# Quartered softmax reciprocals, and the convolution's carried columns moved from VectorE to one GpSimd operation

## The diff under test

The two carried columns of gate and value of a pair are added in one GpSimd operation on a view of both buffers, after VectorE has finished the value block; GpSimd's multiplication and ScalarE's tanh both wait for it (`g_carry`). VectorE's second shifted product now hands the PSUM bank back itself. The products for the next tile's carried columns (`carry`) are computed after the last activation instead of before it. The reciprocals of the softmax denominators of two heads, two operations of 256 columns, become four of 128, put in the order one at a time among the FFN's pieces.

```diff
@@ together()
-                later.extend([("rec", h - 1), ("rec", h), ("mix", h // 2)])
+                later.extend([("rec", (h // 2, n)) for n in range(4)] + [("mix", h // 2)])
@@ buffers
     VL = [f32(6656 + 512 * j, 512) for j in range(2)]
+    GAVL = f32(5632, 2048).rearrange("p (v j t) -> p j v t", v=2, j=2)
@@ GpSimd
                 elif what == "gated":
                     pool.wait_ge(v_empty, ENTRY0[i] + entries.index(("val", m)) + 1)
+                    pool.tensor_tensor(GAVL[:, m % 2, :, 0:2], GAVL[:, m % 2, :, 0:2], ZC[:].rearrange(
+                        "p (v g) t -> p g v t", v=2)[:, m], op=ALU.add).then_inc(g_carry, 1)
+                    pool.wait_ge(g_carry, NC * i + m + 1)
                     pool.tensor_tensor(VL[m % 2], GA[m % 2], VL[m % 2], op=ALU.mult).then_inc(g_mul, 1)
@@ ScalarE
                 elif what == "gated":
-                    act.wait_ge(v_empty, ENTRY0[i] + entries.index(("gate", m)) + 1)
+                    act.wait_ge(g_carry, NC * i + m + 1)
                     if m:
                         act.wait_ge(v_act, NC * i + m)
                     act.activation(TH, GA[m % 2], AF.Tanh, scale=0.5).then_inc(a_tanh, 1)
@@ VectorE, emptied()
                     own_wait()
-                    own(dve.scalar_tensor_tensor(A[:, 2:T], pp[:, 0:T - 2], vcol(V_CW + ch * 3), A[:, 2:T], op0=ALU.mult,
-                                                 op1=ALU.add))
-                    dve.tensor_tensor(A[:, 0:2], A[:, 0:2], ZC[:, ch, :], op=ALU.add).then_inc(v_empty, 1)
-                    if (kind, g) == ("val", NC - 1):
-                        carry()
+                    dve.scalar_tensor_tensor(A[:, 2:T], pp[:, 0:T - 2], vcol(V_CW + ch * 3), A[:, 2:T], op0=ALU.mult,
+                                             op1=ALU.add).then_inc(v_empty, 1)
@@ VectorE, carry()
-                dve.wait_ge(v_empty, e0 + entries.index(("val", NC - 1)) + 1)
@@ VectorE, "act"
                     dve.scalar_tensor_tensor(ACTT[:, m, :], TH, 1.0, VL[m % 2], op0=ALU.add,
                                              op1=ALU.mult).then_inc(v_act, 1)
+                    if m == NC - 1:
+                        carry()
@@ VectorE, "rec"
-                    x, z = 256 * (m % 2), 256 * (m % 2) + 256
-                    if m % 2 == 0:
-                        dve.wait_ge(a_end, 8 * a + m + 2)
+                    pair, n = m
+                    if n == 0:
+                        dve.wait_ge(a_end, 8 * a + 2 * pair + 2)
+                    x, z = 128 * n, 128 * n + 128
                     own(dve.reciprocal(DN[:, x:z], DN[:, x:z]))
```

More of the change, by code:

```diff
@@ L299, in build_program @@
         sem(n) for n in ("v_xadd", "v_ht", "v_xqd", "v_xod", "v_empty", "v_act", "v_own"))
-    g_add, g_sum, g_mul, g_sq, g_own = (sem(n) for n in ("g_add", "g_sum", "g_mul", "g_sq", "g_own"))
+    g_add, g_sum, g_carry, g_mul, g_sq, g_own = (
+        sem(n) for n in ("g_add", "g_sum", "g_carry", "g_mul", "g_sq", "g_own"))
     loads, first, kept = [], {}, {}
```

## The program it belongs to

```python
# attention: softmax over the selected keys and the own block
p = softmax(concat([s_sel, s_own]));  o = p_sel @ v_sel + p_own @ v_own
# FFN, D_FF = 2816
up = h @ w_up                                   # (B, S, 5632)
up = causal_depthwise_conv(up, conv_w, width=3) + conv_b
gate, val = up[..., :D_FF], up[..., D_FF:]
x = x + (silu(gate) * val) @ w_down
```

## Where the time went without the edit

| | |
|---|---|
| time, median of 3 (lowest to highest) | 2623.02 us (2619.48 to 2670.64) |
| profiled execution, its own time | 2614.35 us |
| its span, slowest core (all cores) | 2613.3 us (2596.6 to 2613.3) |
| granted TensorE clock, mean by core | 0.955 to 0.96 of full |
| busy: TensorE, VectorE, ScalarE, GpSimd | 87%, 57%, 55%, 33% of the span |
| L1408 and L1411, VectorE, 352 each | 746 and 748 ns each |
| L1450, VectorE, 176 | 683 ns each |
| L1169 and L1170, ScalarE, 352 each | 778 and 167 ns each |
| L1153, ScalarE, 128x1024 | 1023 ns each |
| L563, GpSimd, 176 | 1275 ns each |

### Its profile

One profiled execution on the slowest core, in us unless ns is written; L12 is line 12 of the kernel. 1 busy time (PEld: TensorE's weight loads), 2 busy tenths in 40 slices (PEclk: granted clock), 3 DMA queues, 4 the chain that ended last, 5 costly groups with the idle time before them and its releaser, 6 DMA issues.

```text
span 2613.3 us, 39870 instructions; the slowest of 8 cores (2596.6 to 2613.3 us)
## 1 busy us (share of the span) xinstructions
PE 2263.4 (87%) x10815; PEld 1023.0 (39%) x10815; DVE 1490.5 (57%) x2655; ACT 1446.5 (55%) x2498; POOL 854.4 (33%) x1081
## 2 busy tenths in 40 slices
PE   4658887798898989988899989999899998999799
PEld 1423333243343434443344434444344443444233
DVE  4455775357745677356665566455565455562384
ACT  3326553266535666266663677646777367783452
POOL 2343463224522254123432244221442222221042
PEclk9779999899999999999999999999999999999999
DMA  7847799843355233643346433364233642226234
GB/s 145 163 123 177 172 190 203 208 121 119 112 166 170 86 115 103 202 130 99 99 123 193 126 90 115 106 190 125 91 102 104 192 114 87 81 77 188 74 121 137
DMA packets 118628, 348.82 MB, mean 133 GB/s; under 512 B 15728, under 2 KB 21616, under 8 KB 117872
## 3 DMA queue, kind: packets, MB, share of 16 engines
q0 software_dynamic: 70496, 254.87, 35.3%
q1 hardware_dynamic: 47920, 91.39, 12.5%
HBM read 329.99 MB, written 48.76 MB: 145 GB/s over the span
## 4 chain that ended last, share of the span: by engine, by line
PE 55%; DVE 12%; issue 10%; DMA 10%; ACT 7%; POOL 6%; DVEq 0%; SPq 0%; ACTq 0%; POOLq 0%
PE dd L580 20%; PE dd L931 9%; PE dd L893 6%; DMA kept_d<-WR 6%; PE dd L873 6%; PE dd L705 4%; DVE SCR L1408 3%; PE dd L757 2%; POOL SCR L563 2%; DVE SCR L1464 2%; ACT PT L1153 2%; POOL SCR L515 1%; PE dd L660 1%; DVE SCR L1411 1%; DVE HT L1238 1%
## 5 line engine op out<-in xcount | busy, mean ns | idle before, releaser
L580 PE MATMUL dd<-HT,WR 128*128 128x512 bf16 (+1 forms) x3648 | 909.7, 386 | 79.3 <-DVE SCR L1413 66.2
L451 POOL DMA_DIRECT2D WR<-kept_d x448 | 249.5, 557 | 1015.8 <-PE dd L580 403.3
L580 PEld LDWEIGHTS dd<-HT,WR 128*128 128x128 bf16 x3648 | 353.7, 99 | 521.4 <-issue 155.4
L1153 ACT ACTIVATE PT<-dd 128x1024 bf16<-128x1024 f32 (+4 forms) x472 | 384.6, 827 | 190.2 <-PE dd L880 88.1
L1408 DVE SCALAR_TENSOR_TENSOR SCR<-dd,VEC,SCR 128x511 f32<-128x511 f32 x352 | 262.7, 746 | 252.2 <-ACT ZZ L1170 250.6
L563 POOL TENSOR_TENSOR SCR<-SCR 128x512 f32<-128x512 f32 x176 | 224.4, 1275 | 376.8 <-DVE SCR L1413 336.8
L931 PE MATMUL dd<-SCR,WR 128*128 128x512 bf16 x1408 | 327.5, 383 | 18.7 <-DMA WR<-w_dn 14.2
L1169 ACT ACTIVATE SCR<-dd,VEC 128x512 f32<-128x512 f32 x352 | 273.7, 778 | 108.2 <-PE dd L580 103.6
L873 PE MATMUL dd<-QTA,KR 80*128 80x512 bf16 x896 | 272.6, 387 | 44.8 <-ACT SCR L1153 24.2
L1411 DVE SCALAR_TENSOR_TENSOR SCR<-dd,VEC,SCR 128x510 f32<-128x510 f32 x352 | 263.3, 748 | 38.5 <-DVE SCR L1408 2.3
L1153 ACT ACTIVATE SCR<-dd 128x1024 bf16<-128x1024 f32 (+4 forms) x232 | 179.7, 775 | 69.1 <-PE dd L880 34.6
(11 more groups left out here) (134 smaller groups left out, 2810.6 us busy)
## 6 DMA issues: line engine op xcount, KB each, us to landing
WR<-kept_d POOLq DMA_DIRECT2D x252, 512.0 KB, 4.2
WR<-kept_d POOLq DMA_DIRECT2D x112, 352.0 KB, 4.0
XS<-xT SPq DMA_DIRECT2D x112, 256.0 KB, 5.4
WR<-kept_d POOLq DMA_DIRECT2D x84, 256.0 KB, 3.6
kept_d<-WR POOLq DMA_DIRECT2D x36, 512.0 KB, 8.6
XT<-xT SPq DMA_DIRECT2D x64, 256.0 KB, 5.8
yT<-OST SPq DMA_DIRECT2D x64, 256.0 KB, 5.3
WR<-w_up POOLq DMA_DIRECT2D x22, 512.0 KB, 8.9
```

The source lines that it names most:

```text
L451: pool.dma_start(out=w_slot(n), in_=loads[n][0]).then_inc(ld_w[n % SLOTS], 16)
L580: mm = pe.matmul(PSB[bank][:, 0:cols], wt[:, k, cc * 128:(cc + 1) * 128], src[:, k, 0:cols], start=(k == 0), stop=(k == KC - 1))
L1153: act.activation(PT3[m % 3][:, q0:end], DD[m % 2][:, q0:end], AF.Exp, scale=0.125).then_inc(a_pt, 1)
```

## Measured

Slower: a run takes 12.6% more time than it did.

The changed kernel takes 2946.4 us against 2623.0 us, about 323 us more: the ratio to the kernel before is 1.126, 95% interval 1.122 to 1.130. Ratios and profiles go by executions in which no die ran at a lower granted clock than the other; of the first experiment's four only two were such (2631.0 and 2632.8 us; the others took 2853.2 and 2870.7), and these two stand for it.

The account below looks back on a forecast made before the run. The prediction took TensorE as busiest in the FFN stretches, fed by ScalarE's and VectorE's fixed orders. Its terms, +37 + 92 - 15 = +114 us, gave 2737 us, 2640 to 2820 in 8 of 10 cases.

Parts of the forecast that it names:

- The stall itself: ScalarE's tanh, waiting for value block and GpSimd's columns, starts 2.1 us later; about 370 us over 176 pairs.
- how much of it reaches the end: Seven stretches with attention: 0.6 of 2.1 us comes through for each of 154 pairs, 92 us, an estimate.
- the sum would have come: Whole kernel: last stretch +37, stretches with attention +92, savings -15, together +114 us.
- The chain of operations that each pair must pass there: Last stretch: gate copy, products, activation, products, carry, tanh, about 5.9 us against 4.2; 22 pairs lose 37 us.
- The gain: FFN stretches: earlier bank hand-back and shorter reciprocals save about 15 of TensorE's 66.2 us of waits for PSUM banks.

Follow-up runs that it names:

- the first experiment: The changed kernel with GpSimd's one addition split in two, ScalarE's tanh waiting for the gate's columns alone: 2631.0 and 2632.8 us.

## Review

### Why the time rose by far more than predicted

The main cause: ScalarE's tanh of a pair (a gate block and a value block of the FFN), which had needed VectorE's gate block only, had to wait for the value block as well, since one GpSimd operation served both halves. ScalarE works in order, so the exponentials and copies behind that tanh stood still with it, and TensorE with them. That wait alone, put into the kernel before without anything else of the change, made it 1.111 times as long (1.105 to 1.116), of the 1.126 that the whole change cost; with the gate's columns added on GpSimd early and the tanh waiting for those alone, but all else of the change in place, the kernel took 2631.0 us, about 0.8 per cent more than the kernel before, which took 2611.3 us beside it.

Point by point:

- **The stall itself was predicted rightly.** From one pair of the timeline the prediction read 2.1 us for each of 176 pairs, about 370 us of new waiting of ScalarE ahead of the tanh. Measured: 192.5 us before and 562.9 us after, 370 us more. It is not luck of the sum: in each of the eight stretches (a stretch is the FFN of one tile of positions, in the first seven interleaved with the attention of the next) the wait grew by 1.9 to 2.2 us for a pair.
- **The step that failed is how much of it reaches the end.** For the seven stretches with attention the prediction let 0.6 of the 2.1 us through, 92 us in all, because TensorE's own work and a lookahead of two attention units were to hide the rest. The time for a pair grew by 1.14 us in the first of these stretches and by 2.82 and 2.75 us in the sixth and seventh, 2.0 us on average (14.0 / 7), which is 294 us over 7 x 21 periods. With 2.0 in place of 0.6 the sum would have come to about 330 us, and 323 were measured.
- **Where some was hidden.** In the first three stretches the wait grew by 1.98, 2.16 and 2.05 us for a pair and the time by 1.14, 1.36 and 1.56: a quarter to two fifths was hidden. In the fourth to the seventh stretch more came out than went in (2.13, 2.27, 2.82 and 2.75 us of time for 1.94, 2.06, 2.24 and 2.12 of wait). TensorE had been busy for 79% of the first stretch and 93% of the seventh (103.4 of 130.4 us and 162.7 of 174.2). The prediction had counted on TensorE's own work to hide the stall; among these seven stretches, less was hidden the fuller TensorE was. The exponentials behind the tanhs also become more from stretch to stretch (34 in the first, 110 in the seventh), and the two were not tried apart.
- **Why so little was hidden.** A delay is made good only where the delayed engine can catch up afterwards. Here the trace shows the engines in a ring: ScalarE's tanh waits for VectorE's value block, VectorE for ScalarE's copies, those for TensorE's matmuls, and TensorE, after two units, for the exponentials behind the tanh. In one stall of the seventh stretch TensorE ran on for 1.6 us after ScalarE had stopped (2500.65 to 2502.25) and then stood for 3.87 us; when the exponentials came, ScalarE in turn had to wait 1.54 us for TensorE before its next copy, shown here. That this ring is what kept the engines from catching up is argued from such stalls; only ScalarE's link of it, below, was changed in a run.

```profile
2509.86 0.78 ACT L1174 ACTIVATE SCR<-dd,VEC 128x512 f32<-128x512 f32 x1 [1.54 <-PE dd L585]
```

- **That it is the order on ScalarE in these stretches was shown by one run.** With the tanh put behind the exponentials of the next two pieces, and every wait and GpSimd's operation as in the change, the kernel took 2698.3 us, 1.032 times the kernel before (1.028 to 1.036). The stretches with most exponentials were back at their old pace (8.34 us for a pair, 8.30 before, 11.05 with the change); the last stretch, without any, stayed at 5.69 us. The Trainium skill (PSUM — Partial Sum Buffer, "Engine vs sequencer instructions") calls the queues of ScalarE, VectorE and GpSimdE "strict FIFO". The trace agrees: ScalarE ran nothing for 3.79 us ahead of the tanh of the stall above, and its next two exponentials stood too, though TensorE, which ran nothing from 2502.25 to 2506.13, had their scores done.
- **TensorE's clock fell too, for which the prediction had no term.** The granted clock of the sixth stretch was 0.98 of full before the change and 0.89 after it, and TensorE's busy time in that stretch rose from 152 to 173 us with nearly the same matmuls (715 and 725 in the two windows). These are the windows of the sixth stretch and of the last one, before and then after (length, then busy us and count of TensorE, its weight loads, VectorE, ScalarE and GpSimd, then granted clock, DMA share and GB/s):

```profile
1837.70:2005.60 167.90, 152.20 (x715) 67.84 (x714) 102.84 (x170) 127.85 (x209) 65.52 (x70) 0.98 0.31 96
...
2491.40:2572.10 80.70, 75.56 (x336) 31.04 (x335) 75.08 (x147) 46.16 (x105) 37.95 (x42) 1.00 0.39 129
```

```profile
2010.80:2237.70 226.90, 173.15 (x725) 72.10 (x726) 97.92 (x135) 128.32 (x208) 68.54 (x90) 0.89 0.23 71
2786.70:2906.10 119.40, 79.07 (x337) 29.88 (x335) 73.63 (x105) 43.89 (x106) 40.60 (x64) 1.00 0.26 86
```

  In the stall above, the granted clock was 1.00 until TensorE stopped for 3.87 us and 0.50 in the 5 us behind: the lower of the clock's two levels, 1.2 instead of 2.4 GHz, at which four matmuls took 1.91 us instead of 1.02. Over all eight stretches TensorE's busy time rose from 1000 to 1109 us. With the tanh put behind the exponentials it was 1021 us, and the granted clock of the sixth stretch 0.97: the clock fell with the stalls and came back with most of them gone:

```profile
1878.40:2044.80 166.40, 152.76 (x711) 67.81 (x709) 99.66 (x135) 124.15 (x205) 68.67 (x90) 0.97 0.33 96
```

  The Trainium skill (TensorE: Matmul & The Clock Gate, "HAM oscillation — how this bites in real kernels") tells of a matmul kernel in which a wait for DMA throttles TensorE anew at every step. The stalls here agree with it in kind, though TensorE waited for ScalarE. How much of the 333 us between the two profiled executions the slower matmuls make was not measured. They are not needed for a stall to come out: the last stretch had a granted clock of 1.00 before and after and grew by 1.84 us for a pair.
- **The last stretch came out as predicted, in part by luck.** The chain of operations that each pair must pass there was summed to 5.9 us and the loss to 37 us; measured were 5.69 us and 38.7 us (119.4 against 80.7). The pair's time before was read as 4.2 us from a window that ran past the stretch's last tanh; it was 3.85. The two errors, 0.2 and 0.35 us, nearly cancel.
- **The gain is shown for the reciprocals alone.** The reciprocals in quarters, put alone into the kernel before, gave a ratio of 0.9952 (0.9927 to 0.9977), about 13 us; 15 us were allowed for that and the earlier hand-back of banks together. The hand-back had no run of its own. In the changed kernel TensorE waited more for banks, 104.0 us instead of 66.2, as VectorE was itself held up: its first shifted product waited 599 us for ScalarE's copies, 251 before.
- **GpSimd's part is small.** With the wait alone, the last stretch took 5.49 us for a pair; with the whole change it took 5.69. In 20 of its 22 pairs the tanh began 0.5 us after VectorE's value product ended with the change (GpSimd's 0.19 us and two hand-offs) and 0.2 us after it with the wait alone; in return VectorE's own additions are gone from the pair. That the rest of the difference, 1.126 against 1.111, is this link too was not tried by itself.

### What to carry to other kernels

Merging two small operations into one gives the merged one the later of the two inputs, and every consumer of the earlier half inherits that wait: count what the merging saves (here one GpSimd operation of about 0.2 us for a pair; VectorE's two additions of 0.15 us are saved with two GpSimd operations as well) against how much later its first consumer starts (2.1 us). When that consumer sits in an in-order queue ahead of work that a busy engine needs, charge the stall in full unless the stalled engines show slack that lets them catch up; a lookahead of two units did not hide a stall that came back with every pair here, and hid a good part of it only in the first three stretches, where TensorE had been busy for 79 to 88% of the time. The best cure here was to keep the two halves apart, which left about 0.8 per cent of loss. Where such a wait cannot be avoided, put the waiting instruction behind the urgent ones in its engine's order: that took the loss here from 12.6 to 3.2 per cent.

### What the runs showed of the hardware that was not expected

- With the gate's and the value's columns added apart, GpSimd's addition of two columns took 204 ns on average for the value's and 466 ns for the gate's, at the same shape; both halves in one operation took 211 ns. What ran beside it on VectorE goes with it: of the 176 gate additions 134 took 0.5 us or more, and all of these overlapped VectorE's last product of an activation (both of its large operands in SBUF) for at least 0.45 us; the other 42 took about 0.2 us, and only three of them touched that product, for 0.05 us at most. VectorE's shifted products, which read one operand from PSUM, ran beside 18 of the short ones from start to end. One of each, with VectorE's operation ahead:

```profile
302.97 0.68 DVE L1456 SCALAR_TENSOR_TENSOR SCR<-SCR 128x512 bf16<-128x512 f32 x1
...
303.20 0.51 POOL L560 TENSOR_TENSOR SCR<-SCR,ZC 128x2 f32<-128x2 f32 x1 [1.38 <-DVE SCR L1421]
...
1644.37 0.75 DVE L1418 SCALAR_TENSOR_TENSOR SCR<-dd,VEC,SCR 128x511 f32<-128x511 f32 x1 [0.67 <-ACT ZZ L1180]
...
1644.80 0.19 POOL L560 TENSOR_TENSOR SCR<-SCR,ZC 128x2 f32<-128x2 f32 x1
```

  No run was made to move the two apart.
- VectorE's reciprocal of 128 columns took 923 ns and that of 256 took 1728: about 0.12 us for each extra operation.
